# Spilled-token matmuls of a mixture-of-experts stage issued panel by panel instead of in two blocks, with their PSUM banks rearranged

**Profiler page.** One profiled execution on the slowest core, in us unless ns is written; L12 is line 12 of the kernel. 1 busy time (PEld: TensorE's weight loads), 2 busy tenths in 40 slices (PEclk: granted clock), 3 DMA queues, 4 the chain that ended last, 5 costly groups with the idle time before them and its releaser, 6 DMA issues.

```text
span 2516.6 us, 41350 instructions
## 1 busy us (share of the span) xinstructions
PE 2415.4 (96%) x14175; PEld 1959.8 (78%) x14272; DVE 1504.4 (60%) x1486; ACT 1236.5 (49%) x1261; POOL 345.0 (14%) x378
## 2 busy tenths in 40 slices
PE   7999999999999989985999999999999999999996
PEld 6987777898888878984778777777777787777775
DVE  4311333342332224345789978798877898788977
ACT  6412444321111111144667766676756776667765
POOL 0000000000000000115112111312112211212120
PEclk9999999999999999997999999999999999999998
DMA  4133232323422312535799998999989998989997
GB/s 131 35 42 60 67 72 67 67 40 51 51 51 51 117 67 84 179 110 201 273 353 381 342 345 293 330 347 346 336 287 316 377 378 307 325 304 378 345 346 287
DMA packets 262381, 537.08 MB, mean 213 GB/s; under 512 B 28984, under 2 KB 79928, under 8 KB 261184
## 3 DMA queue, kind: packets, MB, share of 16 engines
q1 hardware_dynamic: 241280, 489.35, 58.5%
q0 software_dynamic: 21024, 46.65, 6.8%
HBM read 493.32 MB, written 42.63 MB: 213 GB/s over the span
## 4 chain that ended last, share of the span: by engine, by line
PE 51%; DVE 1%; issue 1%; ACT 0%; DMA 0%; POOL 0%; ACTq 0%; DVEq 0%; POOLq 0%
PE m_gate L2169 5%; PE m_gate L2165 5%; PE m_gate L2167 5%; PE m_lin L2165 5%; PE m_lin L2169 5%; PE m_y L2165 5%; PE m_lin L2167 5%; PE m_y L2169 4%; PE m_y L2167 4%; PE m_spill L2206 3%; PE m_spill L2218 2%; PE m_turn L2157 1%; PE m_lin L2175 1%; PE m_lin L2143 1%; PE m_gate L2143 1%
## 5 line engine op out<-in xcount | busy, mean ns | idle before, releaser
L1981 DVE TENSOR_TENSOR m_w_lo<-raw,m_w_hi 128x2048 fp32r<-128x2048 f32 x384 | 871.7, 2289 | 205.2 <-ACT m_w_hi L1851 198.6
L1851 ACT CAST m_w_hi<-raw 128x2048 fp32r<-128x2048 f32 x384 | 735.8, 1917 | 353.2 <-PE m_lin L2169 243.9
L107 PE MATMUL c_bank<-h_hi_r,ring_hi 128*128 128x512 f32 x640 | 251.8, 393 | 0.9 <-PEq L397 0.9
L109 PE MATMUL c_bank<-h_lo_r,ring_hi 128*128 128x512 f32 x640 | 249.5, 390 | 0.0
L110 PE MATMUL c_bank<-h_hi_r,ring_raw_r 128*128 128x512 f32 x640 | 249.2, 389 | 0.0
L2165 PE MATMUL m_gate<-m_w_hi,m_x_hi 128*128 128x512 f32 x512 | 218.1, 426 | 0.0
L2165 PE MATMUL m_y<-m_w_hi,m_a_hi 128*128 128x512 f32 x512 | 210.0, 410 | 1.8 <-DVE m_a_lo L2033 1.8
L148 ACT CAST ring_hi<-ring_raw 128x2048 fp32r<-128x2048 f32 x43 | 82.2, 1911 | 259.9 <-DMA ring_raw<-in_w_in 130.3
L2169 PE MATMUL m_gate<-m_w_hi,m_x_lo 128*128 128x512 f32 x512 | 200.7, 392 | 0.0
L2167 PE MATMUL m_gate<-m_w_lo,m_x_hi 128*128 128x512 f32 x512 | 200.2, 391 | 0.0
L2165 PE MATMUL m_lin<-m_w_hi,m_x_hi 128*128 128x512 f32 x512 | 200.0, 391 | 0.0
(11 more groups left out here) (336 smaller groups left out, 4472.1 us busy)
## 6 DMA issues: line engine op xcount, KB each, us to landing
raw<-in_w_gate_up SPq DMA_DIRECT2D x512, 512.0 KB, 11.3
raw<-in_w_down SPq DMA_DIRECT2D x256, 512.0 KB, 12.0
ring_raw<-in_w_in SPq DMA_DIRECT2D x31, 1024.0 KB, 9.5
gates<-work POOLq DMA_DIRECT2D x32, 256.0 KB, 3.0
work<-gates SPq DMA_DIRECT2D x8, 1024.0 KB, 6.9
v<-in_x SPq DMA_DIRECT2D x8, 512.0 KB, 11.8
ring_raw<-in_w_branch_b SPq DMA_DIRECT2D x4, 1024.0 KB, 5.0
ring_raw<-in_w_branch_a SPq DMA_DIRECT2D x4, 1024.0 KB, 5.1
```

The source lines that it names most:

```text
L107: pe.matmul(out, left_hi(k), right_hi(k), start=first and k == kts[0], stop=False, skip_group_check=True)
L109: pe.matmul(out, left_hi(k), right_lo(k), start=False, stop=False, skip_group_check=True)
L1851: act.copy(w_hi[:, p % WS].rearrange("p k b n -> p (k b n)"), raw[:, raw_slot(m)].rearrange("p k b n -> p (k b n)")).then_inc(signals.whi, 1)
L1981: dve.tensor_tensor(w_lo[:, p % WS].rearrange("p k b n -> p (k b n)"), raw[:, raw_slot(m)].rearrange("p k b n -> p (k b n)"), f32(w_hi[:, ...
```

**Old kernel.**

- time, median of 3 (lowest to highest): 2519.83 us (2518.19 to 2523.8)
- profiled execution: its time, its span: 2518.19 us, 2516.6 us
- TensorE (PE) busy in the span: 2415.4 us, 96%
- VectorE (DVE) busy: 1504.4 us, 60%
- ScalarE (ACT) busy: 1236.5 us, 49%
- DMA: 537.08 MB, mean 213 GB/s
- mean granted TensorE clock: 0.987

**Computes.**

```python
def moe_ffn(h, w_router, b_router, w_gate_up, b_gate_up, w_down, b_down):
    ...
    top_logit, top_idx = lax.top_k(logits, TOP_K)            # 4 of 32 experts for each of 1024 tokens
    gates = jax.nn.softmax(top_logit, axis=-1)
    ...
    gu = lax.ragged_dot(xs, w_gate_up, group_sizes) + b_gate_up[e_sorted]
    gate, lin = jnp.split(gu, 2, axis=-1)
    gate = jnp.minimum(gate, SWIGLU_LIMIT)
    lin = jnp.clip(lin, -SWIGLU_LIMIT, SWIGLU_LIMIT)
    act = (lin + 1.0) * (gate * jax.nn.sigmoid(SWIGLU_ALPHA * gate))
    out = lax.ragged_dot(act, w_down, group_sizes) + b_down[e_sorted]
    ...
```

**Change tried.** The gate/up accumulators of the spill get a half of `p_spill` for each j, each opened with its own bias matmul. The down accumulator moves to `p_turn`, and the two transposes of the spill's activations are made together, after p = 8, into `p_gate[1]`, with one copy out instead of two. TensorE issues gate/up panels 4 to 7 one after each of p = 2 to 5, gate/up panels 0 to 3 of the next super one after each of p = 8 to 11, down panels 8 and 9 after p = 10, and 10 and 11 after p = 11. The first super's panels 0 to 3 are interleaved with the main products ahead of the loop. The waits follow.

```diff
--- before.py
+++ after.py
@@ -1616,7 +1616,6 @@
         p_gate, p_lin = [psum(f"gate{j}") for j in range(2)], [psum(f"lin{j}") for j in range(2)]
         p_y = [psum(f"y{b}") for b in range(2)]
         p_turn, p_spill = psum("turn"), psum("spill")
-        s_y, s_h = p_spill[:, 0:256], p_spill[:, 256:512]
 
         def end(n):
             return ctx.enter_context(nc.semaphore(f"m_{n}"))
@@ -1865,20 +1864,19 @@
                 with act.If(hb > 0):
                     act.wait_ge(signals.s_gu, GU * nb + (OPEN + 4 * j + 4))
                     act.wait_ge(signals.s_activated, 2 * nb + (OPEN + j))
-                    act.activation(gate_s[:, :], s_h[:, 0:P], ACT.Sigmoid, scale=ALPHA) \
+                    act.activation(gate_s[:, :], p_spill[:, 256 * j:256 * j + P], ACT.Sigmoid, scale=ALPHA) \
                         .then_inc(signals.s_sig, 1)
 
             def a_split(j, t):
                 act.wait_ge(signals.turned, 2 * t + (OPEN + j + 1))
                 act.copy(a_hi[:, 4 * j:4 * j + 4].rearrange("p k c -> p (k c)"), p_turn[:, :]).then_inc(signals.ahi, 1)
 
-            def as_copy(j, hb, nb):
+            def as_copy(hb, nb):
                 with act.If(hb > 0):
-                    act.wait_ge(signals.s_turned, 2 * nb + (OPEN + j + 1))
-                    act.copy(a_s[:, 4 * j:4 * j + 4].rearrange("p k c -> p (k c)"), p_turn[:, 0:P]) \
-                        .then_inc(signals.s_copied, 1)
-
-            def store(t, hb, nb, hb_next, at):
+                    act.wait_ge(signals.s_turned, nb + (OPEN + 1))
+                    act.copy(a_s[:, :, :].rearrange("p k c -> p (k c)"), p_gate[1][:, 0:256]).then_inc(signals.s_copied, 1)
+
+            def store(t, hb, nb, at):
                 act.wait_ge(signals.scattered, t + (OPEN + 1))
                 act.wait_ge(signals.out_listed[0], 16 * t + 16)
                 act.wait_ge(signals.panel_done, at)
@@ -1888,8 +1886,7 @@
                 with act.If(hb > 0):
                     act.wait_ge(signals.out_listed[1], 16 * NG * nb + 16 * NG)
                     act.wait_ge(signals.s_dn, 4 * nb + (OPEN + 4))
-                    act.wait_ge(signals.s_gu, GU * nb + 4 * hb_next + (OPEN + GU))
-                    act.activation(ys_out[:, :], s_y, ACT.Copy,
+                    act.activation(ys_out[:, :], p_turn[:, 0:256], ACT.Copy,
                                    scale=f32(slot_out[:, 1, 1:2])).then_inc(signals.s_stored, 1)
 
             def root(i, rows):
@@ -1920,7 +1917,7 @@
                         .then_inc(s_rooted, 1)
 
             def body(t, tail=False):
-                hb, nb, hb_next, _ = about(act, held, t)
+                hb, nb, _, _ = about(act, held, t)
                 for p in range(MP):
                     if p == 0:
                         s_sigmoid(0, hb, nb)
@@ -1935,10 +1932,8 @@
                         s_sigmoid(1, hb, nb)
                     if p == 7:
                         a_split(1, t)
-                    if p == 5:
-                        as_copy(0, hb, nb)
-                    if p == 10:
-                        as_copy(1, hb, nb)
+                    if p == 9:
+                        as_copy(hb, nb)
                     if p == 9 and not tail:
                         sigmoid(0, t + 1)
                     if not tail:
@@ -1951,7 +1946,7 @@
                 if tail:
                     last_rows(hb, nb)
                 else:
-                    store(t, hb, nb, hb_next, count(t, MP - 1))
+                    store(t, hb, nb, count(t, MP - 1))
 
             split(0, 6, 0)
             for r in range(2):
@@ -2018,10 +2013,10 @@
             def s_activate(j, hb, nb):
                 with dve.If(hb > 0):
                     dve.wait_ge(signals.s_sig, 2 * nb + (OPEN + j + 1))
-                    dve.tensor_tensor(gate_s[:, :], s_h[:, 0:P], gate_s[:, :], ALU.mult) \
+                    dve.tensor_tensor(gate_s[:, :], p_spill[:, 256 * j:256 * j + P], gate_s[:, :], ALU.mult) \
                         .then_inc(signals.s_gated, 1)
-                    dve.wait_ge(signals.s_turned, 2 * nb + (OPEN + j - 1))
-                    dve.tensor_scalar(act_s[:, j], s_h[:, P:2 * P], 1.0 + LIMIT,
+                    dve.wait_ge(signals.s_turned, nb + OPEN)
+                    dve.tensor_scalar(act_s[:, j], p_spill[:, 256 * j + P:256 * j + 2 * P], 1.0 + LIMIT,
                                       1.0 - LIMIT, ALU.min, ALU.max).then_inc(signals.s_taken, 1)
                     dve.wait_ge(signals.s_gated, 2 * nb + (OPEN + j + 1))
                     dve.wait_ge(signals.s_taken, 2 * nb + (OPEN + j + 1))
@@ -2047,6 +2042,7 @@
                     if p == 3 and not tail:
                         x_split(0, t + 1)
                         dve.wait_ge(signals.panel_done, count(t, 0))
+                        dve.wait_ge(signals.s_gu, GU * nb + 5 * hb + OPEN)
                         pick_expert(0, t + 1, signals.picked_gu)
                     if p == 4 and not tail:
                         x_split(1, t + 1)
@@ -2101,7 +2097,7 @@
                     dve.wait_ge(signals.out_listed[1], 16 * NG * nb + 16 * NG)
                     dve.wait_ge(signals.s_dn, 4 * nb + (OPEN + 4))
                     dve.wait_ge(old_spill, 16)
-                    dve.scalar_tensor_tensor(out=ys_out[:, :], in0=s_y, scalar=f32(slot_out[:, 1, 1:2]),
+                    dve.scalar_tensor_tensor(out=ys_out[:, :], in0=p_turn[:, 0:256], scalar=f32(slot_out[:, 1, 1:2]),
                                              in1=xs_g[:, :], op0=ALU.mult, op1=ALU.add).then_inc(s_summed, 1)
                 for i in range(FIRST, TT):
                     norm(i)
@@ -2194,12 +2190,13 @@
                 j = m // 4
 
                 def into(g):
-                    return s_h[SPILL * g:SPILL * (g + 1), :].rearrange("p (b n) -> p b n", b=2)
+                    out = p_spill[SPILL * g:SPILL * (g + 1), 256 * j:256 * j + 256]
+                    return out.rearrange("p (b n) -> p b n", b=2)
 
                 if m % 4 == 0:
                     for g in range(NG):
                         right = b_split[:, 0:2 * F].rearrange("p (b j n) -> p b j n", b=2, j=2)
-                        pe.matmul(into(g), pick[:, j, 0:SPILL], right[:, :, j, P * g:P * g + P], start=j == 0,
+                        pe.matmul(into(g), pick[:, 0, 0:SPILL], right[:, :, j, P * g:P * g + P], start=True,
                                   stop=False, skip_group_check=True)
                 for k in range(2):
                     for g in range(NG):
@@ -2210,20 +2207,21 @@
             def s_down(m):
                 if m == GU:
                     for g in range(NG):
-                        pe.matmul(s_y[SPILL * g:SPILL * (g + 1), :], pick[:, 1, 0:SPILL],
+                        pe.matmul(p_turn[SPILL * g:SPILL * (g + 1), 0:256], pick[:, 1, 0:SPILL],
                                   b_split[:, 2 * F + 256 * g:2 * F + 256 * g + 256], start=True, stop=False,
                                   skip_group_check=True)
                 for k in range(2):
                     for g in range(NG):
-                        mm = pe.matmul(s_y[SPILL * g:SPILL * (g + 1), :], a_s[:, 2 * (m - GU) + k],
+                        mm = pe.matmul(p_turn[SPILL * g:SPILL * (g + 1), 0:256], a_s[:, 2 * (m - GU) + k],
                                        raw[:, raw_slot(m), k, g // 2, 256 * (g % 2):256 * (g % 2) + 256], start=False,
                                        stop=m == MP - 1 and k == 1, skip_group_check=True)
                 mm.then_inc(signals.s_dn, 1)
 
-            def s_turn(j, hb, nb):
-                with pe.If(hb > 0):
-                    pe.wait_ge(signals.s_activated, 2 * nb + (OPEN + j + 1))
-                    pe.transpose(p_turn[:, 0:P], act_s[:, j], cst["ident"][:, :]).then_inc(signals.s_turned, 1)
+            def s_turn(nb):
+                pe.wait_ge(signals.s_activated, 2 * nb + (OPEN + 2))
+                for j in range(2):
+                    tr = pe.transpose(p_gate[1][:, j * P:(j + 1) * P], act_s[:, j], cst["ident"][:, :])
+                tr.then_inc(signals.s_turned, 1)
 
             def body(t, tail=False):
                 hb, nb, hb_next, _ = about(pe, held, t)
@@ -2235,6 +2233,7 @@
                     if m is not None:
                         pe.wait_ge(signals.wlo, count(t, at))
                     if p == 0:
+                        pe.wait_ge(signals.s_copied, nb + OPEN)
                         pe.wait_ge(signals.xs_copied, nb + hb + OPEN)
                     if p == 4:
                         pe.wait_ge(signals.picked_dn, t + (OPEN + 1))
@@ -2245,45 +2244,44 @@
                         pe.wait_ge(signals.picked_gu, t + (OPEN + 2))
                     if p == 10:
                         pe.wait_ge(signals.alo, 2 * t + (OPEN + 2))
-                        s_turn(1, hb, nb)
                     if m is not None and m >= GU:
                         down(m, at)
                     elif m is not None:
                         gate_up(m, at)
```

(49 more changed lines are left out.)

**Estimate beforehand.** TensorE was taken as the bound, DMA as second limit. Some 85 more blocks at 0.2 us add 17 us, about 3 us comes back: 14 us slower, 2534 us, between 2517 and 2552; chance of slower by over 0.2%: 0.68.

**Outcome.** The edit cost 1.4% of the run time.

| | before | changed |
|---|---|---|
| time, median (lowest to highest) | 2521.35 us (2518.19 to 2523.8) | 2558.07 us (2555.9 to 2560.06) |
| ratio to before, 95% interval | | 1.0142 (1.013 to 1.0154) |
| span of the profiled execution | 2516.6 us | 2553.1 us |
| mean granted TensorE clock | 0.987 | 0.985 |

The change makes the kernel 36.7 us slower. The forecast was 14 us slower, at most 2552 us, so the direction was right and the size was not.

The account below looks back on a forecast made before the run.

Parts of the forecast that it names:

- TensorE is the bound, and no new wait is worth counting: Experts stage: TensorE busy 99%, DMA second; SyncE's 327.3 us of waits stay hidden, hardly any old wait to remove.
- 6.0 us of small waits: Experts stage before the change: TensorE's longest kind of wait, read as 6.0 us in all.
- its rival: Experts stage: short steady blocks cost nothing, even panel supply removes small waits and the opening block; 2511 us, chance 0.14 (faster).
- The number of blocks: Experts stage, 13 spills: three blocks each before, ten after, fewer where spills follow on each other; some 85 more.
- The price of a block: Changes between wide and spill products on TensorE: one block takes 5.14 us against 4.94 us of parts, 0.2 us extra.
- The gain that was counted on: Merged transposes and the first super's spill hidden behind the opening waits: about 3 us given back.
- the opening block: First super: its 3.6 us of spill, to be hidden behind the opening waits; about 3 us back with merged transposes.
- the merged transposes: Transposes of the spill's activations made together; with the first super's spill hidden, about 3 us back.

**Why the prediction had the direction right and the size wrong.**

**TensorE is the bound, and no new wait is worth counting: right but for the first super.** In the experts stage TensorE is busy over 99% of the time before and after. A super without a spill takes 36.02 us before and 35.87 us after the change. SyncE's waits for spill products rise from 327 us to 410 us and none of that reaches TensorE. But in the first super TensorE's wait for VectorE's activations grows from 0.7 to 2.4 us. And the forecast read 6.0 us of small waits in the kernel before, which its rival counted on removing; they are places where a bias product has a weight load but no matmul record, and not waits.

**The number of blocks: right.** The forecast said that each of the 13 spills would be issued in about ten separate blocks where three did before, some 85 more. The traces count 34 blocks (runs of spill products with no full-width product between them) before and 119 after.

**The price of a block: wrong, and this is the step that failed.** The forecast put 0.2 us on each block, from one block of 64 products of before, the sum of whose parts left 0.2 us over. The short blocks of the changed kernel cost 0.35 us where a float32 product follows and 0.23 us where the bf16 biases follow. Every block of before ended in front of the biases, so the block that was sampled was of the cheap kind. The sum also read too little off it: it counted 3.5 us for the 64 products, which at the measured 0.213 us for four are 3.4 us, and so the same block cost 0.25 to 0.27 us. Why a bias behind the block is cheaper was not tested; its weights load in 0.10 us against 0.19 us. Over the stage the losses at blocks rise from about 9 us to about 35 us, 26 us and not 17 us.

**The main cause is the switch of TensorE between tiles of 128 and of 32 weight columns, 85 times more often.** While wide products follow on each other, the weights of the next load behind the running one. At a switch they do not: in the changed kernel the weight loader is idle for 0.36 us in front of a short spill block and for 0.41 us at its end. Four runs bear on it. With all of the change in place except that the spill products were issued in 49 blocks, the kernel took 2528.4 us (ratio to before 1.0036, 1.0023 to 1.0048); the change itself, run with the same register bounds, stood at 1.0142 (1.0125 to 1.0159). With the blocks left where the change puts them, but the gate/up products of the spill made with weights of 128 columns, the loss at a block of the same length fell from 0.35 us to 0.01 us and the kernel took 2532.2 us (one execution) against 2520.8 us before; in it, four narrow bias products alone still cost 0.43 us for 0.1 us of work, so it is not the number of instructions. With long blocks cut in two (gate/up panels issued two by two and not four by four), each further block lengthened its super by 0.38 us (float32 product behind) or 0.25 us (biases behind). And with long blocks, some 90 more conditional bodies on TensorE, each empty but for a wait already met, left the time where it was (2543.8 against 2544.1 us), so it is not the conditional bodies that cost.

The Trainium skill, "TensorEngine Tiling (Array Packing)", section Key Properties, says that a change of the tiling mode, as against another tile of the same mode, drains TensorE. The traces agree: 0.35 us at a block of 16 products with a change of mode, and 0.01 us at one of the same length that changes the type alone.

**What else the forecast left out.** Seven waits of 0.6 us, 4.1 us in all, appear at the end of the loop body where a block of 16 products now stands in place of 64. They are gone in the kernel with 49 blocks, which has no block at that place. The trace gives no releaser for them. A short block may no longer cover the sequencer's work at the loop's end, and it fits that the changed kernel's own blocks of 32 and 48 products at that place show no such wait. But in the kernel with weights of 128 columns a block of the same 0.85 us of work stands there, with a quarter of the instructions, and shows none either. So the length of the block alone does not explain it, and the cause stays open. The end of the kernel is 3.7 us longer: GpSimd waits 9.0 us instead of 5.4 us for a scatter. In the kernels with long blocks and the rest of the change it is 8.2 to 9.0 us as well, so it goes with the rearrangement and not with the count of blocks; its cause was not isolated.

**The gain that was counted on did not come.** The forecast gave back 3 us for the opening block, hidden behind the first waits, and for the merged transposes. Instead, from the transposes of the first super's tokens to those of the second TensorE takes 33.2 us where it took 30.3 us: the wait for VectorE's activations is 1.7 us longer and there are two more blocks, some 0.6 us. The stretch started 1.5 us earlier than before, so its end comes 1.4 us later. That start varies from 1176.6 to 1182.1 us between the kernels, which differ little up to there. The small gain that did come, 0.15 us in each of ten supers without a spill, 1.5 us, was not forecast.

**The sum.** In round numbers, 26 us at blocks, 4 us at the loop's end, 1.5 us lost in the first super (from its mark to the next it is 3.5 us longer, where others of its kind are 2.0 us longer), 1.5 us gained in supers without a spill: 30 us of the 31.4 us that the loop grew by. With 1.4 us ahead and 3.7 us behind that makes 36.5 us of span, and 36.7 us of time.

**The range.** It ended at 2552 us. It allowed the count of blocks to be off, but hardly the price of one, which was a single reading with 0.05 to 0.15 us of error on it; 85 blocks make 4 to 13 us of that.

**What to carry to other kernels.**

Where small products with narrow weights are mixed into a stream of full-width ones and TensorE is the bound, count the changes between the two and price each by the first free place where it happens in the trace, for every kind of neighbour it will have: here 0.35 us in front of a float32 product, 0.23 us in front of a bf16 one. Work that is dealt out evenly is no gain in itself when the engine has no idle time to fill; keep such products in few, long blocks, or give them the tile of their neighbours. And see what each block frees: with two panels freed one position later still, DMA started again 4 us later, and the waits that followed cost 16 us.

**What the runs showed of the hardware that was not expected.**

- A full-width float32 block between fp32r products costs 0.01 us beyond its work, a block of the same length on tiles of 32 columns 0.35 us.
- The busy time of TensorE hid the loss: it rose by 39.8 us for the same products, some 10 us of it because 96 bias products of before have no matmul record and the rest because the modelled end of one product covers the gap to the next. The idle time of the weight loader, 0.36 us before each block and 0.41 us behind it, shows it at once.
- Some 90 more conditional bodies entered on TensorE's sequencer cost nothing measurable: supers in which nothing waits took the same within 0.1 us, with up to seven more of them each.
- Idle time of TensorE without a releaser need not be a wait: 10 us of it before the change stand where a matmul record is missing beside its weight load.
